# Second expert product of a decoder step: activations as the stationary operand, 96 instead of 80 gathered tokens

## The diff under test

In the second product the activations become the stationary operand and `v` the moving one, 512 columns at a time. The dense tokens fall to 192 = 128 + 64, the gathered ones rise to 96 in 48 steps. The three products of the 128 tokens are three matmuls; of the 64 tokens, high and low part together fill 128 stationary columns for one matmul with the high part of `v`, and one more takes the low part of `v`. So a tile has 20 matmuls of 512 columns in place of 16 of 416 and 16 of 208. A tile is now 2 blocks of experts x 1024 columns, there are 2 passes of 16 tiles per quarter, and half as many activations are split per tile. The sums stand with tokens on the partitions; they are kept in SBUF (`tok_sums`) and turned back by matmuls with the identity (`turn_sums`), the first half of the columns during the last pass, the second half at the end, each followed by `gated_sum`. The last 8 squares go to the sum over TensorE in place of GpSimd. Each gathered step is issued in the same places after an earlier step as before; the steps lie 2.06 tiles apart instead of 2.79 and end behind tile 106 instead of 118.

```diff
-GATHERED = 80
+GATHERED = 96
+WIDE, NARROW = 128, 64
 VN = N - GATHERED
...
-        PASSES, PASS = 4, SEG // 4
+        PASSES, PASS = 2, SEG // 2
...
         def gathered_after(step):
 
-            return 9 + step * (LATE_TILES - 19) // (STEPS - 1)
+            return 9 + step * (LATE_TILES - 31) // (STEPS - 1)
...
-                src = v_dram[q * QUARTER + 4 * t:q * QUARTER + 4 * t + 4, :, at * 512:(at + 1) * 512]
+                src = v_dram[q * QUARTER + 2 * t:q * QUARTER + 2 * t + 2, :, at * D // 2:(at + 1) * D // 2]
...
-                for dt, e in turns:
...
-                    matmul(out[:, 0:2 * VN], w_hi[:, cols], hi_lo, first and e == 0, False)
-                    mm = matmul(out[:, 0:VN], w_lo[:, cols], hi_lo[:, 0:VN], False, last and e == 3)
...
+                def wide(b, f):
+
+                    out, own = ps[V_BANKS[0][f]][:, :], act_hl[:, slot, b, :]
+                    matmul(out, own[:, 0:WIDE], weights(w_hi, b, f), first and b == 0, False)
+                    matmul(out, own[:, 0:WIDE], weights(w_lo, b, f), False, False)
+                    return matmul(out, own[:, VN + NARROW:2 * VN], weights(w_hi, b, f), False, last and b == 1)
+
+                def narrow(b, f):
+
+                    out, own = ps[V_BANKS[1][f]], act_hl[:, slot, b, :]
+                    if not last:
+                        matmul(out[:, :], own[:, WIDE:WIDE + 2 * NARROW], weights(w_hi, b, f), first and b == 0, False)
+                        return matmul(out[PART[0], :], own[:, WIDE:VN], weights(w_lo, b, f), False, False)
...
+            def turn_sums(half):
...
+                    for j in range(4):
+                        kt = HALF_KTS * half + 4 * f + j
+                        out = ps[2 * f + j // 2][:, j % 2 * VN:(j % 2 + 1) * VN]
+                        own = slice(kt * P, (kt + 1) * P)
+                        matmul(out[:, 0:WIDE], tok_sums[0][:, own], ident)
+                        mm = matmul(out[:, WIDE:VN], tok_sums[1][:, own], narrow_fold)
...
             def split_acts(m, part):
 
                 n = n_late + m
-                lo, hi = (act_hl[:, n % 2, 2 * part:2 * part + 2, c * VN:(c + 1) * VN] for c in (1, 0))
-                dve.wait_ge(S("acts_hi"), 2 * m + part + 1)
-                tt(lo, acts_part(m, part), hi.bitcast(F32), ALU.subtract)
+                raw, own = acts_part(m, part), act_hl[:, n % 2, part, :]
                 cols = slice(LO_FRONT, D // 2) if part == 0 else slice(D // 2, D)
                 dve.wait_ge(S("hi_ready"), 2 * dense_index(n) + part + 1)
                 tt(ring_lo[:, n % RING_SLOTS, cols], ring[n % RING_SLOTS][:, cols], hi_slot(n)[:, cols].bitcast(F32),
-                   ALU.subtract).then_inc(S("acts_split"), 1)
+                   ALU.subtract)
+                dve.wait_ge(S("acts_hi"), 2 * m + part + 1)
+                tt(own[:, VN:VN + NARROW], raw[:, WIDE:VN], own[:, WIDE:VN].bitcast(F32), ALU.subtract)
+                tt(own[:, VN + NARROW:2 * VN], raw[:, 0:WIDE], own[:, 0:WIDE].bitcast(F32), ALU.subtract
+                   ).then_inc(S("acts_split"), 1)
```

More of the change, by code:

```diff
@@ L111 @@
 M_HL = M_ACTS + QUARTER * (N + VN)
-M_PICKS = M_HL + 16 * VN
+M_PICKS = M_HL + 8 * VN
 M_SPREAD = M_H2 + 4 * D
@@ L116 @@
 assert M_PICKT + 3 * N <= M_X1 and M_SMALL + 1200 <= M_TMP and M_TMP + SM <= ARENA
-assert M_PICKS + 6 * GATHERED <= M_PICKT and M_SPREAD + 2 * 4 * SM <= M_ACTS and VN % 8 == 0 and GATHERED % 4 == 0
-assert VN == 4 * GATE_BODIES * GATE_TOKENS + GATE_LAST * HOT_TOKENS and 0 < GATE_LAST <= 9 and HOT_TOKENS * NK <= 512
+assert M_PICKS + 6 * GATHERED <= M_VACT and M_SPREAD + 2 * 4 * SM + NARROW <= M_ACTS and VN == WIDE + NARROW and GATHERED % 4 == 0
+assert QUARTER * GATHERED >= D and 8 * N >= D
+assert VN == 4 * GATE_BODIES * GATE_TOKENS + GATE_LAST * HOT_TOKENS and 0 <= GATE_LAST <= 9 and HOT_TOKENS * NK <= 512
 assert 2 * GATE_TOKENS * 3 * QUARTER <= 8 * N and 2 * CHUNK * QUARTER <= M_TMP - M_HOT
@@ L414, in build @@
         late = words(M_ACTS + QUARTER * VN, QUARTER, GATHERED)
+        sums_at = (M_ACTS + QUARTER * VN, M_VACT)
+        tok_sums = [words(at, D) for at in sums_at]
+        narrow_fold = words(M_SPREAD + 2 * 4 * SM, NARROW)
         acts_spill = nc.dram_tensor("acts_spill", (2, P, QUARTER, VN), F32, kind="Internal").ap()
@@ L452, in build @@
         h2_hi, h2_lo = parts("h2_hi", M_H2HI, KT, N), parts("h2_lo", M_H2, KT, N)
-        act_hl = parts("act_hl", M_HL, 2, 4, 2 * VN)
+        act_hl = parts("act_hl", M_HL, 2, 2, 2 * VN)
         def samp(v):
@@ L474, in build @@
         V_ORDER = [q for what, q in segments[4:]]
-        PASSES, PASS = 4, SEG // 4
+        PASSES, PASS = 2, SEG // 2
+        ACT_LOADS = SEG // 4
+        HALF_KTS = KT // PASSES
         def gathered_after(step):
-            return 9 + step * (LATE_TILES - 19) // (STEPS - 1)
+            return 9 + step * (LATE_TILES - 31) // (STEPS - 1)
         def gather_after(m):
@@ L499, in build @@
         assert [t for m in range(LATE_TILES) for t in acts_begun(m)] == [*range(GATHERED)]
-        TURNED = 6
-        assert TURNED * GATHERED <= 512
+        TURNED = 4
+        assert TURNED * GATHERED <= 512 and 2 * VN <= 512
         LATE_COPIED_AT = gathered_after(STEPS - 1)
@@ L504, in build, with kt_taken @@
         LATE_ADDED_AT = LATE_TURNED_AT + 2
[L505 to L508, removed]
+        HALF_TURNED_AT = LATE_TILES - PASS + 1
+        HALF_ADDED = {HALF_TURNED_AT + 2: range(0, 4), HALF_TURNED_AT + 3: range(4, 8)}
+        SQUARES = {HALF_TURNED_AT + 2: range(0, 3), HALF_TURNED_AT + 3: range(3, 6), HALF_TURNED_AT + 4: range(6, 8)}
+        SUM_PLACES = {HALF_TURNED_AT + 7: (1, 2), HALF_TURNED_AT + 8: (3, 4), HALF_TURNED_AT + 9: (5,),
+                      HALF_TURNED_AT + 10: (6, 7)}
+        assert LATE_ADDED_AT < HALF_TURNED_AT and HALF_TURNED_AT + 10 < LATE_TILES
+        V_BANKS = ((4, 6), (5, 7))
+        V_ORDERED = [(e, f) for e in range(2) for f in range(2)]
+        def kt_taken(kt):
+            return 28 + kt + 1 if kt < HALF_KTS else 40 + kt - HALF_KTS + 1
         LO_FRONT = 640
@@ L535, in acts_part @@
             q, _, t = v_place(m)
-            return acts[q % 2][:, 4 * t + 2 * part:4 * t + 2 * part + 2, :]
+            return acts[q % 2][:, 2 * t + part, :]
         def gates3_at(m):
@@ L553, in build @@
         YN_ACT = [kt for kt in range(KT) if kt not in YN_POOL]
-        LATE_SUMS = range(8, KT - 4)
         def a_count(kt):
@@ L763, in _ @@
                 q, at, t = v_place(m)
-                src = v_dram[q * QUARTER + 4 * t:q * QUARTER + 4 * t + 4, :, at * 512:(at + 1) * 512]
+                src = v_dram[q * QUARTER + 2 * t:q * QUARTER + 2 * t + 2, :, at * D // 2:(at + 1) * D // 2]
                 sp.wait_ge(used, n - RING_SLOTS + 1)
-                sp.dma_start(ring[n % RING_SLOTS].rearrange("p (b d) -> p b d", b=4),
+                sp.dma_start(ring[n % RING_SLOTS].rearrange("p (b d) -> p b d", b=2),
                              src.rearrange("b a d -> a b d")).then_inc(landed[n % RING_SLOTS], 16)
@@ L772, in _ @@
                 for b in range(2):
-                    if at == 1 and m // SEG == 1 + b:
+                    if at == 1 and m // SEG == 1 + b and t % 2 == 0:
                         if t == 0:
                             sp.wait_ge(S("acts_split"), 2 * SEG * (1 + b))
-                        load_acts(b, t)
+                        load_acts(b, t // 2)
             for b in range(KT // 2):
@@ L909, in _ @@
                 pool.wait_ge(S(f"c_stored{slot}"), 32)
[L910 to L915, removed]
             pool.wait_ge(S("final_step"), 4)
@@ L1611, in v_tile, with weights @@
                 first, last = m % PASS == 0, m % PASS == PASS - 1
-                both = first or last
-                turns = [(dt, e) for dt in range(4) for e in range(4)] if both else \
-                    [(dt, e) for e in range(4) for dt in range(4)]
-                pe.wait_ge(S("lo_ready"), lo_halves(n) + 1)
-                pe.wait_ge(S("acts_split"), 2 * m + (2 if both else 1))
-                for dt, e in turns:
[L1618 to L1623, removed]
-                    matmul(out[:, 0:2 * VN], w_hi[:, cols], hi_lo, first and e == 0, False)
-                    mm = matmul(out[:, 0:VN], w_lo[:, cols], hi_lo[:, 0:VN], False, last and e == 3)
-                    if last and e == 3 and dt < 3:
+                def weights(w, b, f):
+                    return w[:, b * D // 2 + f * 512:b * D // 2 + (f + 1) * 512]
@@ new lines, in wide @@
+                def wide(b, f):
[8 more added lines that the diff above has]
+                        return matmul(out[PART[0], :], own[:, WIDE:VN], weights(w_lo, b, f), False, False)
+                    matmul(out[PART[0], :], own[:, WIDE:VN], weights(w_lo, b, f), False, False)
+                    return matmul(out[:, :], own[:, WIDE:WIDE + 2 * NARROW], weights(w_hi, b, f), False, b == 1)
@@ new lines, in v_tile @@
+                if not (first or last):
```

(95 more changed lines are left out.)

## What the kernel has to compute

```python
def block(args):
    xt, it, gt = args
    ue = jnp.take(u, it, axis=0)
    act = jax.nn.gelu(jnp.einsum('nd,ned->ne', xt, ue), approximate=False) * gt
    ve = jnp.take(v, it, axis=0)
    return jnp.einsum('ne,ned->nd', act, ve)
...
x = x + g_c * peer_ffn(h, p['peer_wq'], p['peer_keys'], p['peer_u'], p['peer_v'])
...
y = rmsnorm(x, P['norm_final_g']) * (1.0 + scale) + shift
```

## The kernel as it stood

| | |
|---|---|
| time, median of 3 runs | 2677.75 us (2670.01 to 2683.15) |
| the profiled execution's own time | 2672.86 us |
| its span | 2671.1 us |
| TensorE busy, whole span | 2552.1 us (96%) |
| GpSimd busy | 1633.0 us (61%) |
| VectorE busy | 1383.6 us (52%) |
| ScalarE busy | 1083.9 us (41%) |
| mean DMA rate | 240 GB/s |
| chain that ended last | PE 70%, issue 12%, POOL 9%, DVE 5%, DMA 3% |

### Its profile

One profiled execution on the slowest core, in us unless ns is written; L12 is line 12 of the kernel. 1 busy time (PEld: TensorE's weight loads), 2 busy tenths in 40 slices (PEclk: granted clock), 3 DMA queues, 4 the chain that ended last, 5 costly groups with the idle time before them and its releaser, 6 DMA issues.

```text
span 2671.1 us, 56826 instructions
## 1 busy us (share of the span) xinstructions
PE 2552.1 (96%) x23437; PEld 2353.0 (88%) x23437; DVE 1383.6 (52%) x2443; ACT 1083.9 (41%) x1752; POOL 1633.0 (61%) x844
## 2 busy tenths in 40 slices
PE   5899999988979999999999999999989999999997
PEld 4799999657757999999999999999988888888887
DVE  0450355773327455996475010010087878787777
ACT  1333433341213434444333333333444555555555
POOL 0366677012224776888645777777677777777763
PEclk9899999889988999999999999999999999999999
DMA  9987844577764443444545654655589999999984
GB/s 374 395 288 267 279 167 167 181 256 249 249 216 182 159 173 136 163 157 158 197 172 182 247 205 159 250 194 176 168 309 322 322 376 317 331 367 325 315 303 130
DMA packets 213561, 639.92 MB, mean 240 GB/s; under 512 B 16520, under 2 KB 26264, under 8 KB 183832
## 3 DMA queue, kind: packets, MB, share of 16 engines
q1 hardware_dynamic: 176712, 514.54, 55.2%
q0 software_dynamic: 27472, 97.56, 10.2%
q10 hardware_dynamic: 9216, 25.53, 2.4%
HBM read 605.61 MB, written 31.97 MB: 239 GB/s over the span
## 4 chain that ended last, share of the span: by engine, by line
PE 70%; issue 12%; POOL 9%; DVE 5%; DMA 3%; ACT 1%; POOLq 0%; DVEq 0%; ACTq 0%; SPq 0%
PE bank L929 69%; POOL ring_lo L806 8%; DMA kept<-in_peer_v 3%; DVE ring_lo L2782 1%; DVE act_hl L2779 1%; PE bank L932 0%; ACT hi_peer L1686 0%; DVE staged L2844 0%; DMA staged<-in_w_ada 0%; POOL ring_lo L813 0%; DVE staged L2366 0%; DVE staged L2390 0%; ACT act_hl L1686 0%; DVE staged L2772 0%; DVE staged L2805 0%
## 5 line engine op out<-in xcount | busy, mean ns | idle before, releaser
L1686 ACT ACTIVATE hi_peer<-kept 128x1024 fp32r<-128x1024 f32 x544 | 559.3, 1054 | 900.8 <-PE bank L929 761.1
L806 POOL TENSOR_TENSOR ring_lo<-kept,hi_peer 128x1024 fp32r<-128x1024 f32 x288 | 718.7, 2518 | 271.0 <-ACT hi_peer L1686 271.0
L929 PE MATMUL bank<-h_hi,ring_lo 128*128 128x288 f32 x2848 | 839.0, 295 | 0.0
L929 PE MATMUL bank<-act_hl,hi_peer 128*128 128x416 f32 x2048 | 625.1, 370 | 6.6 <-DVE ring_lo L2782 4.3
L929 PE MATMUL bank<-h_hi,hi_peer 128*128 128x288 f32 x2048 | 608.6, 297 | 2.8 <-POOL ring_lo L806 2.6
L929 PE MATMUL bank<-h_lo,hi_peer 128*128 128x288 f32 x2048 | 604.2, 295 | 0.0
L929 PEld LDWEIGHTS bank<-h_hi,ring_lo 128*128 128x128 f32 x2848 | 537.7, 189 | 0.0
L929 PE MATMUL bank<-act_hl,ring_lo 128*128 128x208 f32 x2048 | 528.5, 258 | 0.0
L929 PEld LDWEIGHTS bank<-act_hl,hi_peer 128*128 128x128 f32 x2048 | 385.0, 188 | 46.4 <-issue 31.6
L929 PE MATMUL bank<-staged 64*64 64x64 f32 (+13 forms) x6760 | 390.6, 299 | 32.8 <-issue 19.2
L929 PEld LDWEIGHTS bank<-act_hl,ring_lo 128*128 128x128 f32 x2048 | 391.8, 191 | 0.0
(11 more groups left out here) (261 smaller groups left out, 3116.1 us busy)
## 6 DMA issues: line engine op xcount, KB each, us to landing
kept<-in_peer_u SPq DMA_DIRECT2D x128, 1024.0 KB, 4.8
kept<-in_peer_v SPq DMA_DIRECT2D x128, 1024.0 KB, 8.6
kept<-in_w_ada SPq DMA_DIRECT2D x64, 1024.0 KB, 8.8
kept<-in_w_in SPq DMA_DIRECT2D x50, 1024.0 KB, 4.9
staged<-in_w_ada SPq DMA_DIRECT2D x32, 1024.0 KB, 6.5
kept<-in_w_adaf SPq DMA_DIRECT2D x32, 1024.0 KB, 6.1
kept<-in_w_out SPq DMA_DIRECT2D x16, 1024.0 KB, 5.0
kept<-in_w_q SPq DMA_DIRECT2D x16, 1024.0 KB, 4.7
```

What stands on the lines that cost most here:

```text
L806: pool.tensor_tensor(ring_lo[:, n % RING_SLOTS, cols], ring[n % RING_SLOTS][:, cols], hi_slot(n)[:, cols].bitcast(F32), ALU.subtract).then ...
L929: return pe.matmul(out, lhsT, rhs, start=start, stop=stop)
L1686: return act.activation(out, in_, ACT.Copy)
```

## A guess before measuring

GpSimd was taken to become the limit in place of TensorE: 2673 - 17 = 2656 for TensorE alone, + 38 = 2694, less a little for shorter back-to-back gathers, 2690 us; 8 in 10 between 2650 and 2730.

## On the chip

Run time went up by 3.5%.

The changed kernel takes 2768.79 us (median of 8 runs, 2762.73 to 2775.52), the kernel before 2675.23 us in the same comparison. The ratio is 1.0349, with a 95% interval of 1.0329 to 1.037: 94 us slower. The forecast was 2690 us, between 2650 and 2730.

The account below looks back on a forecast made before the run.

Parts of the forecast that it names:

- TensorE alone: Second product: gain of 35 us, less 15, 3 and 4, with about 4 given back; ends 17 us earlier, at 2656.
- a new tile at 4.55 us: Second product: 20 matmuls of 512 columns at 0.23 us each, against 4.8 us before; 128 x 0.27 = 35 us gained.
- eight gathered steps more: Second product: eight more gathered steps on TensorE of about 1.9 us each, costing 15 us.
- a longer tail: End of the kernel: a longer last step (turn, add, square, sum), costing 4 us.
- GpSimd was forecast to become the limit: Tiles 2 to 105: 602 us of GpSimd work against TensorE's 564; TensorE waits for low parts, about 38 us lost.
- The prediction's way to the other side: Second product: close gathers cost GpSimd about 1.2 us, it keeps up; about 2658 us; faster by over 0.5% given 0.27.
- the sentence on the activations: Gathered steps: a group's last activations are fetched during the tile before use, which can only add waits; no size given.
- the rate of the transfers: Second product: transfers no limit, 2.1 MB in 5.8 us being 360 GB/s where 370 was had with TensorE busy.

## Looking back

### Why the prediction was wrong

The main cause: the changed kernel puts its 48 gathered steps about 2.06 tiles apart instead of 2.79, but leaves each fetch of activations at a fixed number of places behind an earlier step. The last fetch of a group of four tokens is issued 5 places after the first step of the group before; the step that needs it now stands only 4 tiles after that step. GpSimd runs one tile ahead, so the fetch goes out while TensorE is in the last tile before the step; it takes 5.5 to 7.6 us to land where a whole tile takes 4.6, and TensorE waited 21 times, 81.9 us in all, for the activations, which VectorE spreads into the operand as soon as they land, against 8 times and 7.5 us before. Issuing the four fetches in two places instead of four, and nothing else, brought the kernel from 2768.8 to 2691.6 us; setting the gathered steps of the kernel before to the same spacing, with its work unchanged, took it from 2675.9 to 2765.8 us.

The number of waits in the changed kernel follows from the spacing alone. With 96 tokens, 21 of the 23 groups stand 4 tiles behind their predecessor and 2 stand 5; TensorE waited at each of the 21 and at neither of the 2. In the kernel before 8 groups stood 5 tiles behind and 11 stood 6. It had 8 waits too, of 0.9 us on average, but that is a coincidence: four of them are at groups 6 tiles apart, and at all eight the fetch had landed before TensorE fell idle, so that it waited for VectorE to spread and not for a late fetch.

That the kernel would become slower was forecast, and came true for another reason than the one that was priced.

Point by point:

- TensorE alone was put 17 us ahead: a new tile at 4.55 us against 4.8, eight gathered steps more, a longer tail. Right in kind. (The forecast's own two tile times give 0.25 us a tile and 32 us for 128, not the 0.27 and 35 of its sum.) A tile measured 4.58 us; with the fetches in two places and GpSimd relieved of 384 of its 640 columns a tile the kernel took 2665.0 us, 10.8 us under the kernel before. The end step was a little longer than thought: from the last tile's end to the end of the sum of squares 8.1 us instead of 2.4, where 4 us more had been put.
- GpSimd was forecast to become the limit, with 602 us of work where TensorE needs 564, so that TensorE would wait for its low parts and lose 38 us. That wait was wrong: TensorE waited 0.8 us for low parts, and taking 384 of 640 columns from GpSimd while the fetches stayed late gave only 13.5 us. The prediction's way to the other side was that gathers of rows would cost GpSimd only about 1.2 us each and TensorE's gain would stand, 2658 us. Its condition came true (0.98 us and 0.26 before it), its time did not, since it had no late fetch in it either. With the fetches early the kernel took 2691.6 us, and the same relief was then worth 26.5 us; that this lies near 38, and 2691.6 near the forecast of 2690, is luck. What the relief removed there was not the forecast wait for low parts but 16 us of waits for VectorE's spread of the activations, which had taken 2.0 us beside a low part of GpSimd instead of 0.17, and some slow clock; whether the shorter low part or the lighter load of GpSimd was what removed them is not shown.
- The step that failed is the sentence on the activations, which named the cause and gave it no price: "The last activations of a group are now fetched while TensorE is in the tile before they are used, which can only add waits." The trace of before had what the price needs. In the eight groups that stood 5 tiles apart there, the last fetch was issued 0.3 to 3.2 us into TensorE's tile, 1.7 in the mean, and the fetches took 6.0 us in the median to land; a new tile was put at 4.55 us. So, as an estimate from these rows, each late group would wait 1.7 + 6.0 - 4.55 = 3.15 us, and 21 groups 66 us. Measured were 81.9 us, 3.9 each: the fetches went out as far into the tile, but took 6.6 us in the mean to land.
- The clock had no term either. Behind 20 of the 21 waits TensorE ran the gathered step in part or whole at the granted clock of 0.50; one that was looked at closely took 3.42 us instead of 1.86. The 21 steps behind a wait took 65 us instead of the 39 that they take at full clock, 26 more, and the slow clock reached into some of the tiles behind them.
- The sum closes on the two profiled executions, which took 2672.9 and 2772.1 us, 99 apart (the medians are 94 apart). Windows from the first to the last dense matmul of the second product, before and after (length in us, then TensorE's busy time; the last three are granted clock, share of DMA and GB/s):

```profile
1929.91:2653.10 723.19, 707.69 (x4771) 635.34 (x4770) 570.41 (x698) 383.13 (x531) 513.10 (x371) 1.00 0.89 314
...
1923.18:2746.13 822.95, 736.21 (x3395) 491.10 (x3394) 492.63 (x877) 337.76 (x524) 523.53 (x415) 0.94 0.83 295
```

TensorE was idle for 15.5 us of this before and for 86.7 after: 71 more (the waits for the activations alone grew by 74). Of its busy time, 6 us lay at the clock of 0.50 before and 84 after, which at half speed loses 3 and 42 us: 39 more. What is left, its matmuls counted at full clock, took 704.7 us before and 694.2 after: 10.5 less. The end behind the last dense matmul grew by 6.2 us, and the first one came 6.7 us earlier. Together 71 + 39 - 10.5 + 6.2 - 6.7 = 99 us. TensorE's own part of this, the last three terms, is 11 us gained where 17 were forecast.
- That the rate of the transfers would be no limit was right for the changed kernel: 315 GB/s in the stretch with gathers, and 387 GB/s over 120 us in the kernel with early fetches and the smaller low part. In that kernel TensorE still waited 11.8 us for gathered rows.

### What to carry to other kernels

When a change moves work closer together, list every transfer whose place is counted from an earlier step, and compare its distance to the use (in tiles, times the new time of a tile) with its time from issue to landing; where the distance has become the shorter one, the difference is lost once for each such use, however idle the engines are. A wait that is only an inequality in the plan ("can only add") needs a count and a price before the sum is made. And give each wait of TensorE the slow clock of the matmuls behind it as well as the wait.

### What the runs showed of the hardware that was not expected

- A fetch of 128 activations (one of 4 bytes for each partition) took as long as a large transfer: where it stood on the chain of the changed kernel, 5.5 to 7.6 us from issue to landing, while the queues moved about 315 GB/s. For comparison, the row gathers of 512 KB had a median of 7.2 us before. Each of these fetches landed 0.2 to 2.4 us behind the row gather that GpSimd had issued 2.7 to 2.9 us before it; whether it stood in line behind that gather is not shown. The Trainium skill ("DMA: Bandwidth & Descriptors", section "Anatomy of one DMA — SWDGE (gpsimd) path") gives a fit of about 2.0 us plus the bytes; here the measurement is about three times that, and it decides. That the load on the queues is the reason is not shown: no run here fetches with idle queues.
- A wait cost TensorE clock as well as time: in one group the granted clock was 0.50 in the gathered step behind a wait of 3.75 us, though it had been 1.00 all through the tile before. Over the 21 waits (2.3 to 6.2 us) this happened 20 times. Two waits of 2.76 us show that it is not certain: behind one the step ran at 1.00, behind the other at 0.56 in the mean.
- The port between VectorE and GpSimd. VectorE's split of 64 columns of activations, 0.21 us alone, took 1.6 us when it began beside a low part of GpSimd, and ended with it. The timeline of the changed kernel shows both cases:

```profile
2319.93 0.21 DVE L2826 TENSOR_TENSOR act_hl<-staged,act_hl 128x64 fp32r<-128x64 f32 x1
...
2325.36 1.94 POOL L827 TENSOR_TENSOR ring_lo<-kept,hi_peer 128x640 fp32r<-128x640 f32 x1 [1.46 <-ACT hi_peer L1735]
...
2325.79 1.59 DVE L2826 TENSOR_TENSOR act_hl<-staged,act_hl 128x64 fp32r<-128x64 f32 x1
```

The small operation ended at 2327.38, GpSimd's at 2327.30. The Trainium skill ("SBUF — State Buffer", section "SBUF: two separate sides") says that the two engines share one pair of ports, and that between an operation of VectorE with two inputs in SBUF and one of GpSimd that reads SBUF, the one that starts later is blocked for the whole instruction of the other; the two end times agree with that. In the kernel with the fetches in two places the spread of 4 columns, 0.17 us elsewhere, took 2.0 us in ten groups and also ended with a low part, and in seven of them TensorE waited for it. There the low part began some 0.4 us after the spread, so the order of starts does not explain it; why it was held up is open.
